# Input projection in wide halves, reordered VectorE and expert-loop steps, and a branch hint ahead of the loop, in a two-layer hybrid trunk

## The chip, the cores and the metric

One core of a Trainium2 chip. The metric is the device time of one execution in microseconds, the median of the runs shown. All weights stream from HBM during the run.

## The reference, cut to what matters

Two layers on 256 tokens of width 1024, in float32. Each is a mixer and a channel part:

```
proj = h @ w_in
q_a, lat, k_rope, q_idx, k_idx, w_idx, u_pool, q_c, k_c, v_c, gates = split(proj)
y_a = dsa_attention(rope(q_a), rope(k_rope) | lat @ w_uk, lat @ w_uv, indexer top 64 keys)
y_b = multiscale_pool(u_pool)
y_c = stick_breaking_attention(q_c, k_c, v_c)     # heads of 64, sums of log-sigmoids
merged = g_a * (y_a @ w_br_a) + g_b * (y_b @ w_br_b) + g_c * (y_c @ w_br_c)
x = x + gt1 * rmsnorm(merged @ w_out)
# layer 0: swiglu(h) with d_ff 2816;  layer 1: the top 2 of 8 experts, d_ff 1408 each
logits = h @ w_router;  out += combine[:, e] * swiglu(h, w_gate[e], w_up[e], w_down[e])
x = x + gt2 * rmsnorm(out)
```

The shifts, scales and gates of each layer come from a conditioning vector times `w_ada`.

## The kernel before, in words

**Products.** Every float32 operand of a large product is split into a high and a low part, and a product is three matmuls, high by high, low by high, high by low (`mm3`). The 256 tokens are TT = 2 tiles of P = 128, the width is KD = 8 chunks of 128 rows. For natural columns the tokens are the stationary operand and the weights move; for turned columns it is the other way round.

**Weights.** They come in slots of up to 1 MB (KD x 256 columns) through a ring of NS = 6 places, all issued from SP's queue in one fixed order (`mixer_slots`); in layer 0 quarters of the conditioning weights ("ada") stand in that order between the slots of the input projection. ScalarE copies a slot to its high part (`high_part`, L1390, into `wh` or `whx`, the place by `high_place`), then another engine subtracts to get the low part (`lower_part`, L629): GpSimd for mixer weights, in four pieces, VectorE in one piece for feed-forward and expert weights. `wait_split` is TensorE's wait for both. A slot may be refilled once the product that reads it is through.

**Mixer.** TensorE goes through the slots j = 0 to 19 of the input projection: 0 to 3 and 4 (the pool's) natural, 5 and 6 (q_c, k_c) turned, 7 (v_c) natural, 8 to 19 (gates) turned. Slot 3 is 84 columns wide, all others 256; each product of a slot fills half of a PSUM bank, and `JOBS` deals the banks. In layer 0 the very first slot is consumed piece by piece as the low parts come. After slot 7 stand the transposes, after 8 the indexer, after 9 latent and pool, and stick-breaking attention is spread over 10 to 16. VectorE has an order of its own for the same j: `sum_beside(j)` adds up conditioning rows (layer 0 alone), `choose_best(l, 1, n)` is n rounds of the top-64 selection of the second tile, `choose_mask` its end, `stick_positive` and `stick_softplus` the two VectorE steps of head j - 10. Then follow the branch products, `merge` (VectorE multiplies and adds, ScalarE makes the high half of each merged pair at L1594, VectorE the low half at L1839), and four output slots.

**Experts.** Layer 1's route is a product with `w_router` (8 columns), a transpose of the logits, and a selection on VectorE. `gather` collects up to 128 tokens of an expert by matmuls with a selection matrix `sel`; ScalarE and VectorE split the result (`gathered_raw`, `gathered_high`, `gathered_low`). A loop over E = 8 experts runs on each engine; on TensorE (L1329) it turns `sel`, loads the expert's token count and branches to a body for up to 128 tokens (`few_tokens`) or to one for more. With these inputs the second expert takes the long body, the seven others the short one, about 54.6 us each. The short body ends in the branch at L1337. The loop is made with a hint for its own back edge. VectorE makes the low parts of the expert's ring entries: `low_next(e, ...)` those of the next expert at an expert's end, `low_moe(i, e)` entry i at its place in the expert; `add_unit` (L1996) adds the expert's output, `select` (L1943) makes the next selection matrix.

## Time and profile before

| | |
|---|---|
| median of 3 runs | 1211.08 us (1209.78 to 1211.12) |
| the profiled execution's own time | 1209.36 us |
| its span, first to last instruction | 1207.4 us |
| TensorE's granted clock, mean | 0.953 |
| TensorE / VectorE / ScalarE / GpSimd busy | 92% / 67% / 55% / 28% |
| moved from and to HBM | 287 MB, 238 GB/s |

The profiled execution lies within the range of the timed ones. Busy shares are means over the span; the order in which waits end is in the timelines.

### The profile page before, as it was taken

The page shows a single profiled execution, that of the slowest core. Times are in us where ns is not written, and L with a number is a line of the kernel's source. Part 1 is how long each engine was busy: PE and PEld are TensorE (multiplying, and loading weights), DVE is VectorE, ACT ScalarE, POOL GpSimd, SP SyncE. Part 2 cuts the span into 40 slices and gives each one's busy share as a digit, 9 for nine tenths or more (in the row PEclk, how much of TensorE's full clock was granted, in tenths as well). Part 3 has the DMA queues.
Part 4 walks back from the last instruction along what each step waited for, and adds up shares of the span by engine and source line. Part 5 has one row for each costly group of instructions (what it writes and reads, how often), then busy time and mean ns, then how long its engine had stood idle before and what let it go on. Part 6 is the DMA issues. An engine that isn't in the chain of part 4 may idle for free.

```text
span 1207.4 us, 18116 instructions
## 1 busy us (share of the span) xinstructions
PE 1106.8 (92%) x7016; PEld 987.1 (82%) x7017; DVE 813.1 (67%) x847; ACT 664.8 (55%) x702; POOL 342.3 (28%) x293
## 2 busy tenths in 40 slices
PE   2699899889999998999998689799899999999996
PEld 2699889879988996998997468699787878787885
DVE  6585767768766876427227567544678797979796
ACT  2335565454332335356664557443568786868774
POOL 1678468841000003875768200000000000000000
PEclk8689899999998998899999879899999999999998
DMA  9987566349887886554344338555589898989882
GB/s 337 317 297 235 195 216 224 136 181 334 297 299 245 323 296 187 175 175 132 114 156 144 102 126 287 204 178 184 175 313 331 296 347 280 347 302 325 324 315 87
DMA packets 142460, 287.85 MB, mean 238 GB/s; under 512 B 10020, under 2 KB 69564, under 8 KB 142140
## 3 DMA queue, kind: packets, MB, share of 16 engines
q1 hardware_dynamic: 132476, 260.43, 62.8%
q0 software_dynamic: 6832, 26.22, 5.9%
q8 instruction: 48, 0.79, 0.3%
q10 hardware_dynamic: 3088, 0.28, 0.2%
q14 instruction: 16, 0.13, 0.0%
HBM read 285.86 MB, written 1.05 MB: 238 GB/s over the span
## 4 chain that ended last, share of the span: by engine, by line
PE 75%; DVE 11%; issue 4%; ACT 4%; DMA 3%; POOL 2%; DVEq 1%; SPq 0%; ACTq 0%; POOLq 0%
PE ps L840 73%; DVE acc L1704 3%; ACT wh L1390 2%; POOL wl L629 1%; DVE wl L629 1%; DMA ring<-in_w_up_moe 1%; DVE big L1996 1%; DMA ring<-in_w_down_dense 1%; DVE big L1864 1%; ACT xn L1577 1%; PE ps L1140 1%; DVE x L1880 1%; DMA bias<-in_b_ada 0%; PE ps L898 0%; DVE xn L1804 0%
## 5 line engine op out<-in xcount | busy, mean ns | idle before, releaser
L1390 ACT ACTIVATE wh<-ring 128x2048 fp32r<-128x2048 f32 (+3 forms) x146 | 264.9, 1825 | 166.5 <-DMA ring<-in_w_up_dense 34.1
L629 POOL TENSOR_TENSOR wl<-ring,wh 128x512 fp32r<-128x512 f32 (+2 forms) x224 | 300.2, 1375 | 142.4 <-ACT wh L1390 134.9
L840 PE MATMUL ps<-hTh,wl 128*128 128x256 f32 x976 | 274.8, 282 | 0.0
L629 DVE TENSOR_TENSOR wl<-ring,wh 128x2048 fp32r<-128x2048 f32 (+1 forms) x90 | 193.9, 2177 | 63.4 <-ACT wh L1390 63.2
L840 PE MATMUL ps<-hTh,wh 128*128 128x256 f32 x760 | 217.7, 286 | 3.6 <-DVE hTl L1684 2.1
L629 DVE TENSOR_TENSOR wl<-ring,whx 128x2048 fp32r<-128x2048 f32 (+2 forms) x90 | 182.0, 2047 | 52.4 <-ACT whx L1390 52.4
L840 PE MATMUL ps<-hTl,wh 128*128 128x256 f32 x760 | 214.8, 283 | 0.0
L1390 ACT ACTIVATE whx<-ring 128x2048 fp32r<-128x2048 f32 (+2 forms) x90 | 154.1, 1721 | 69.3 <-DMA ring<-in_w_down_dense 31.2
L840 PEld LDWEIGHTS ps<-hTh,wl 128*128 128x128 f32 x976 | 187.3, 192 | 0.0
L800 POOL TENSOR_SCALAR var<-ss 128x1 f32<-128x1 f32 (+1 forms) x17 | 4.5, 267 | 548.8 <-ACT xn L1357 548.7
L840 PEld LDWEIGHTS ps<-hTh,wh 128*128 128x128 f32 x760 | 146.8, 193 | 7.2 <-issue 6.9
L840 PEld LDWEIGHTS ps<-hTl,wh 128*128 128x128 f32 x760 | 146.8, 193 | 0.1
L1704 DVE SCALAR_TENSOR_TENSOR acc<-ring,cond,acc 128x1024 f32<-128x1024 f32 x84 | 122.8, 1461 | 7.1 <-DMA ring<-in_w_ada 4.9
L840 PE MATMUL ps<-wl,xgh 128*128 128x512 f32 (+1 forms) x336 | 126.1, 375 | 0.0
L840 PE MATMUL ps<-wl,hidh 128*128 128x512 f32 x286 | 112.4, 393 | 0.0
L840 PE MATMUL ps<-wh,hTh 128*128 128x256 f32 (+2 forms) x256 | 84.7, 331 | 15.6 <-DVE hTl L1839 6.7
L840 PE MATMUL ps<-wh,hTl 128*128 128x256 f32 (+2 forms) x256 | 83.6, 327 | 0.0
L840 PE MATMUL ps<-wl,hTh 128*128 128x256 f32 (+2 forms) x256 | 83.5, 326 | 0.0
L840 PE MATMUL ps<-wh,xgh 128*128 128x512 f32 (+1 forms) x196 | 76.4, 390 | 4.2 <-issue 4.2
L840 PE MATMUL ps<-wh,xgl 128*128 128x512 f32 (+1 forms) x196 | 74.0, 378 | 2.2 <-issue 2.2
L840 PE MATMUL ps<-whx,hidh 128*128 128x512 f32 x182 | 72.6, 399 | 1.7 <-DVE wl L629 1.7
L840 PE MATMUL ps<-whx,hidl 128*128 128x512 f32 x182 | 71.3, 392 | 0.0
(259 smaller groups left out, 2108.6 us busy)
## 6 DMA issues: line engine op xcount, KB each, us to landing
ring<-in_w_down_moe SPq DMA_DIRECT2D x40, 1024.0 KB, 5.0
ring<-in_w_in SPq DMA_DIRECT2D x38, 1024.0 KB, 5.2
ring<-in_w_gate_moe SPq DMA_DIRECT2D x32, 1024.0 KB, 7.1
ring<-in_w_up_moe SPq DMA_DIRECT2D x32, 1024.0 KB, 5.2
ring<-in_w_ada SPq DMA_DIRECT2D x24, 1024.0 KB, 7.4
ring<-in_w_ada POOLq DMA_DIRECT2D x24, 1024.0 KB, 7.6
ring<-in_w_gate_moe SPq DMA_DIRECT2D x16, 768.0 KB, 4.5
ring<-in_w_up_moe SPq DMA_DIRECT2D x16, 768.0 KB, 4.5
```

What stands on the lines that cost most here:

```text
L629: last = eng.tensor_tensor(low_of(key)[:, c], ring[:, slot(key), c], high_of(key)[:, c].bitcast(F32), ALU.subtract)
L800: pool.tensor_scalar(v, ss[:, n, t:t + tiles], EPS, None, ALU.add).then_inc(var_done, tiles)
L840: return pe.matmul(o, a, b, start=start, stop=stop, **kw)
L1140: last = pe.transpose(ps[:, 2, r * P:(r + 1) * P], hid[:, r * P:(r + 1) * P], ident)
L1390: act.activation(high_of(key), ring[:, slot(key), 0:width(key)], ACT.Copy).then_inc(high, 1)
L1577: last = act.activation(s, s, ACT.Exp, bias=nmax[:, l, t, i:i + 1], accum_out=psum_exp[:, l, t, i:i + 1])
L1704: last = dve.scalar_tensor_tensor(out=o, in0=w[:, kk, :], scalar=cond[:, k:k + 1], in1=o, op0=ALU.mult, op1=ALU.add)
L1864: i = dve.tensor_tensor(resid[:, t, c], src, gtg[g][:, c], ALU.mult)
L1880: dve.scalar_tensor_tensor(out=x[:, t, :], in0=resid[:, t, :], scalar=rstd[:, n, t:t + 1], in1=x[:, t, :], op0=ALU.mult, op1=ALU.add).then ...
L1996: dve.scalar_tensor_tensor(out=o, in0=ps[:, 4 + b, :], scalar=comb[:, t, bass.ds(e, 1)], in1=o, op0=ALU.mult, op1=ALU.add).then_inc(free[4 ...
```

## The change

It has these parts.

1. **Natural columns in three groups.** Slots 0 to 3, 6 and 7 of the input projection become three groups of 512, 512 and 340 columns (84 and v_c's 256), each in two slots that hold half the rows (k = 0 to 3, then 4 to 7), with one PSUM bank for each token tile. q_c and k_c are slots 4 and 5. The first slot of a group is free for refill at a count `half_used`. The first two slots of layer 0 are consumed by pieces. ScalarE copies a bank per tile; both rotations that were due after slots 2 and 3 wait for slot 3.
2. **VectorE's order at j = 10 and 11.** Two rounds of the selection and the mask go behind the positive part of head 1, the sum for slot 12 behind its soft-plus.
3. **Output slots.** The low part of the fourth is made by VectorE behind the merge, the high part of the second has a place of its own, and that of the third is made one pair later.
4. **Route.** The hidden state is stationary and `w_router` moves, so that the logits come out by token; the copy and transposes go.
5. **Gather and experts.** Gathered halves are counted one by one, on ScalarE and on TensorE; the turned selection doesn't wait for them. Entry 3's low part is made at the end of the expert before. TensorE loads the next expert's token count at the end of an expert.
6. **Branch hint.** A hint at a place executed once, directly ahead of the loop, names the branch that closes the short body.

```diff
-    W_IN_SLOTS = [(0, 256), (256, 256), (512, 256), (768, C_U - 768), (C_U, 256), (C_QC, 256),
-                  (C_KC, 256), (C_VC, 256)] + [(C_G + 256 * j, 256) for j in range(3 * D // 256)]
+    NATURAL = {1: [(0, 512)], 3: [(512, 512)], 7: [(1024, C_QC - 1024), (C_VC, 256)]}
+    IN_HALF = {0: (1, 0), 1: (1, 1), 2: (3, 0), 3: (3, 1), 6: (7, 0), 7: (7, 1)}
+    TURNED = {4: C_QC, 5: C_KC}
...
-        return ("vector" if key[0] in ("gate", "up", "down") else "gpsimd",)
+        return ("vector" if key[0] in ("gate", "up", "down") or key[0] == "out" and key[2] == 3 else "gpsimd",)
+    PIECEWISE = [("in", 0, 0), ("in", 0, 1)]
...
-            return SPLITS.index(key) % NP
+            return NP if key[0] == "out" and key[2] == 1 else SPLITS.index(key) % NP
...
-                last.then_inc(gathered, 1)
+                    if k % 4 == 3:
+                        last.then_inc(gathered, 1)
...
+                        if (kind, ch) == ("gate", 0):
+                            pe.wait_ge(xg_ready, 2 * e + h + 1)
...
                 last_down()
+                pe.reg_load(tokens_here, tokens_of[0:1, bass.ds(e + 1, 1)])
...
+                        group, h = IN_HALF[j]
+                        w = sum(n for _, n in NATURAL[group])
+                        wt = pair_tile(("in", l, j), w, KH)
+                        for t in range(TT):
...
+                            for kk in range(KH):
+                                k = KH * h + kk
...
+                                last = mm3(bank("in", l, group, t)[:, 0:w], tokens(k, slice(t * P, (t + 1) * P)), [x[:, kk, :] for x in wt], k == 0, k == KD - 1)
...
-                        last = mm(bank("route", l)[0:E, 0:T], wroute[:, k, :], hraw[:, k // 2, (k % 2) * T:(k % 2 + 1) * T], k == 0, k == KD - 1)
+                        for t in range(TT):
+                            at = (k % 2) * T + t * P
+                            last = mm(bank("route", l)[:, t * E:(t + 1) * E], hraw[:, k // 2, at:at + P], wroute[:, k, :],
+                                      k == 0 and t == 0, k == KD - 1 and t == TT - 1, skip_group_check=True)
...
+                    tokens_here = pe.alloc_register("tokens_here")
+                    pe.reg_load(tokens_here, tokens_of[0:1, 0:1])
+                    ahead = pe.mark_branch_hint_location()
                     with nc.Fori(0, E, engines=[pe.engine], hint_back_edge=True) as e:
-                        pe.wait_ge(xg_ready, e + 1)
...
-                        pe.br_cond(has_few(pe, e), on_true="pe_few_tokens", on_false="pe_many_tokens")
+                        pe.br_cond(pe.snap(tokens_here) <= P, on_true="pe_few_tokens", on_false="pe_many_tokens")
                         with nc.body("pe_few_tokens", valid_engines=[pe.engine]):
                             few_tokens(e)
-                            pe.br("pe_expert_end")
+                            pe.br("pe_expert_end").branch_hint(ahead)
...
-                    if m == 1:
+                    if m == 2:
                         high_part(("out", l, 2))
...
-                    if j > 10:
+                    if j == 11:
+                        choose_best(l, 1, TOPK // 8 - 6)
+                        choose_mask(l, 1)
+                    if j > 11:
                         sum_beside(j + 1)
                     if 10 <= j < 10 + HC:
                         stick_softplus(l, j - 10)
                     if j == 10:
                         pooled_low(l)
-                        choose_best(l, 1, TOPK // 8 - 3)
-                        choose_mask(l, 1)
+                        choose_best(l, 1, 3)
+                    if j == 11:
+                        sum_beside(12)
...
                 merge(l)
+                lower_part(dve, "vector", ("out", l, 3))
...
+                    low_moe(3, 0)
                     with dve.Fori(0, E) as e:
...
                         select(e + 1)
-                        low_moe(3, e)
...
-                        low_next(e, 2)
+                        low_next(e, 2, 3)
```

**TensorE's entry to the expert loop.** Before (L1329 the loop's head, L1332 the turned selection, L650 the load and test of the token count, L1334 the branch to a body, L840 the products):

```order
L1329 UNCONDITIONAL_BRANCH [waits bank_emptied2]
L1329 BRANCH_PREFETCH_HINT
L1329 ISA
L1332 MATMUL ps<-cst,sel 128x128 [waits gathered_tokens_ready]
L1332 MATMUL ps<-cst,sel 128x128
L650 ISA
L650 TENSOR_LOAD tokens_of
L650 ISA x2
L1334 COMPARE_AND_BRANCH
L1128 ISA
L595 ISA [waits sigmoid_done]
L840 MATMUL ps<-wh,xgh 128x512 [waits weights_low_parts_by_vector]
```

After, with L1370 the new hint, L1371 the loop's head, L1375 the branch and L861 the products:

```order
L1369 TENSOR_LOAD tokens_of [waits bank_emptied2]
L1370 BRANCH_PREFETCH_HINT
L1371 UNCONDITIONAL_BRANCH
L1371 BRANCH_PREFETCH_HINT
L1373 MATMUL ps<-cst,sel 128x128 x2
L1375 COMPARE_AND_BRANCH
L1153 ISA
L1156 ISA [waits sigmoid_done]
L607 ISA [waits gathered_tokens_ready]
L861 MATMUL ps<-wh,xgh 128x512 [waits weights_low_parts_by_vector]
```

The load of the token count has left the loop's head for a place in front of it, the wait for the gathered tokens has moved from the turned selection to the first product, and one more hint stands ahead of the jump and of the loop's own hint.

**VectorE at j = 10 and 11, layer 0.** Before, from the last round of the selection (L1763, L1764) on, with its mask (L1770 to L1773), the positive part (L1779) and soft-plus (L1786) of heads 1 and 2, and sums of conditioning rows (L1702, L1704):

```order
L1764 MATCH_REPLACE xn<-top,xn 128x256
L1763 MAX top<-xn 128x8
L1764 MATCH_REPLACE xn<-top,xn 128x256
L1770 TENSOR_SCALAR xn<-xn 128x256
L1772 TENSOR_TENSOR xn<-xn,cst 128x128
L1773 TENSOR_SCALAR xn<-xn 128x256
L1779 TENSOR_SCALAR multi<-ps 128x384
L1702 TENSOR_SCALAR acc<-ring,cond 128x1024
L1704 SCALAR_TENSOR_TENSOR acc<-ring,cond,acc 128x1024
L1786 TENSOR_TENSOR pT<-multi,pT 128x384
L1779 TENSOR_SCALAR multi<-ps 128x384
```

After, where the same steps are L1810 and L1811, L1817 to L1820, L1826, L1833, and L1749 and L1751:

```order
L1811 MATCH_REPLACE xn<-top,xn 128x256
L1826 TENSOR_SCALAR multi<-ps 128x384
L1810 MAX top<-xn 128x8
L1811 MATCH_REPLACE xn<-top,xn 128x256
L1810 MAX top<-xn 128x8
L1811 MATCH_REPLACE xn<-top,xn 128x256
L1817 TENSOR_SCALAR xn<-xn 128x256
L1819 TENSOR_TENSOR xn<-xn,cst 128x128
L1820 TENSOR_SCALAR xn<-xn 128x256
L1833 TENSOR_TENSOR pT<-multi,pT 128x384
L1749 TENSOR_SCALAR acc<-ring,cond 128x1024
L1751 SCALAR_TENSOR_TENSOR acc<-ring,cond,acc 128x1024
```

The positive part of head 1 now stands two rounds earlier, and its soft-plus ahead of the sum instead of behind it.

**VectorE at the end of an expert.** Before: the low part of the next expert's third entry (L629), then the four sums of this expert (L1996), of which two are shown:

```order
L1981 COMPARE_AND_BRANCH
L626 ISA
L629 TENSOR_TENSOR wl<-ring,wh 128x2048
L1981 UNCONDITIONAL_BRANCH
L2217 REGISTER_ALU
L1996 REGISTER_ALU
L1996 SCALAR_TENSOR_TENSOR big<-ps,comb,big 128x512
L2217 REGISTER_ALU
L1996 SCALAR_TENSOR_TENSOR big<-ps,comb,big 128x512
```

After, with L641 the low parts and L2041 the sums:

```order
L2027 COMPARE_AND_BRANCH
L638 ISA
L641 TENSOR_TENSOR wl<-ring,wh 128x2048
L638 REGISTER_ALU
L641 TENSOR_TENSOR wl<-ring,whx 128x2048
L2027 UNCONDITIONAL_BRANCH
L2268 REGISTER_ALU
L2041 REGISTER_ALU
L2041 SCALAR_TENSOR_TENSOR big<-ps,comb,big 128x512
```

A second low part, that of the fourth entry, from `whx`, now stands ahead of the sums.

## Rows read from the trace of the kernel before

**Rows 1.** The page: busy time by engine, and the chain that ended last.

```profile
...
PE 1106.8 (92%) x7016; PEld 987.1 (82%) x7017; DVE 813.1 (67%) x847; ACT 664.8 (55%) x702; POOL 342.3 (28%) x293
...
PE 75%; DVE 11%; issue 4%; ACT 4%; DMA 3%; POOL 2%; DVEq 1%; SPq 0%; ACTq 0%; POOLq 0%
...
```

**Rows 2.** TensorE's waits: us in total, times, longest.

```profile
...
PE ps L1332 <- DVE xgl L1989: 5.0, 1, 5.0
PE ps L840 <- POOL wl L629: 3.8, 2, 3.4
...
PE ps L840 <- DVE pT L1786: 3.2, 1, 3.2
...
```

**Rows 3.** Stretches: us; busy (x) of PE, PEld, DVE, ACT, POOL; clock, DMA share, GB/s.

```profile
482.30:501.30 19.00, 18.96 (x145) 18.76 (x146) 3.14 (x9) 5.96 (x12) 15.37 (x16) 0.90 0.49 168
501.30:506.40 5.10, 5.10 (x49) 5.10 (x47) 4.22 (x4) 2.40 (x2) 5.10 (x5) 1.00 0.65 206
506.40:509.90 3.50, 3.50 (x18) 3.50 (x18) 3.43 (x5) 2.11 (x2) 3.39 (x4) 0.51 0.51 159
509.90:530.80 20.90, 20.90 (x179) 20.90 (x179) 6.78 (x13) 7.21 (x6) 17.39 (x15) 1.00 0.55 175
145.80:154.80 9.00, 9.00 (x35) 8.18 (x36) 3.60 (x4) 5.11 (x6) 2.29 (x2) 0.50 0.63 223
649.50:653.20 3.70, 3.66 (x9) 2.93 (x10) 3.67 (x4) 1.46 (x3) 3.70 (x3) 0.54 0.89 335
653.20:672.90 19.70, 19.70 (x87) 16.14 (x87) 8.76 (x7) 5.58 (x5) 14.67 (x12) 1.00 0.51 161
1034.30:1088.80 54.50, 53.20 (x263) 44.79 (x263) 45.88 (x35) 41.80 (x40) 0.00 (x0) 1.00 0.92 318
```

**Rows 4.** Timeline around slot 8, layer 0: start, us, engine, line, idle before.

```profile
...
95.61 22.12 POOL L629 TENSOR_TENSOR wl<-ring,wh 128x512 fp32r<-128x512 f32 x16 [3.67 <-ACT wh L1390]
...
102.85 0.37 PE L840 MATMUL ps<-hTh,wh 128*128 128x256 f32 x1
...
```

**Rows 5.** Timeline of VectorE before the soft-plus of head 1, layer 0.

```profile
...
142.04 2.17 DVE L1704 SCALAR_TENSOR_TENSOR acc<-ring,cond,acc 128x1024 f32<-128x1024 f32 x1
144.14 1.61 DVE L1786 TENSOR_TENSOR pT<-multi,pT 128x384 f32<-128x384 f32 x1
...
```

**Rows 6.** Timeline at the merge's end, layer 1.

```profile
...
640.10 6.80 POOL L629 TENSOR_TENSOR wl<-ring,wh 128x512 fp32r<-128x512 f32 x4 [2.91 <-ACT wh L1390]
...
645.58 1.91 ACT L1390 ACTIVATE wh<-ring 128x2048 fp32r<-128x2048 f32 x1 [5.56 <-PE ps L840]
...
648.04 1.35 DVE L1839 TENSOR_TENSOR hTl<-pT,hTh 128x512 fp32r<-128x512 f32 x1 [2.29 <-ACT hTh L1594]
...
```

**Rows 7.** Timeline at the head of an expert, VectorE, then TensorE.

```profile
...
1095.35 6.69 DVE L629 TENSOR_TENSOR wl<-ring,whx 128x2048 fp32r<-128x2048 f32 x3
...
1088.81 0.49 PE L840 MATMUL ps<-wh,xgh 128*128 128x512 f32 x1 [0.54 <-issue]
...
1097.68 0.50 PE L840 MATMUL ps<-whx,xgh 128*128 128x512 f32 x1 [0.35 <-DVE wl L629]
...
```

**Rows 8.** Timeline of small products, and of ScalarE behind the gather.

```profile
...
24.70 3.58 PE L840 MATMUL ps<-cst,acc 128*128 128x1 f32 x16 [5.83 <-DVE acc L1704]
...
683.15 5.67 PE L840 MATMUL ps<-big,wroute 128*8 128x256 f32 x16 [0.78 <-DVE big L1675]
689.49 0.26 PE L1315 MATMUL ps<-cst,rot 8*128 8x8 f32 x2 [0.67 <-DVE rot L1893]
...
701.68 2.91 ACT L1405 ACTIVATE big<-ps,modc 128x128 f32<-128x128 f32 x8 [8.45 <-PE ps L840]
...
```

**Rows 9.** The closing branch, a hole in expert 3, instruction packets: ns min/median/max.

```profile
...
L1337 PEldq COMPARE_BRANCH  x7: 195/195/5989, 761.4 to 1196.0; - x7
...
873.20 0.39 PE L840 MATMUL ps<-wh,xgl 128*128 128x512 f32 x1 [2.20 <-issue]
...
q8 instruction: 48, 0.79, 0.3%
...
```

More of the change, by code:

```diff
@@ L599, in width @@
             if key[0] == "in":
-                return KD * W_IN_SLOTS[key[2]][1]
+                return KH * sum(w for _, w in NATURAL[IN_HALF[key[2]][0]]) if key[2] in IN_HALF else KD * 256
             if key[0] == "out":
@@ L711, in _ @@
                     d = sp.dma_start(place(s, D, 2), quarter_rows(l, j, key[3]))
+                elif kind == "in" and j in TURNED:
+                    d = columns(s, w_in[l], TURNED[j], 256)
                 elif kind == "in":
-                    d = columns(s, w_in[l], *W_IN_SLOTS[j])
+                    group, h = IN_HALF[j]
+                    total, at = sum(w for _, w in NATURAL[group]), 0
+                    for c0, w in NATURAL[group]:
+                        if at > 0:
+                            d.then_inc(loaded[s], 16)
+                        d = sp.dma_start(place(s, total, KH)[:, :, at:at + w],
+                                         w_in[l][KH * P * h:KH * P * (h + 1), c0:c0 + w].rearrange("(k p) n -> p k n", p=P))
+                        at += w
                 elif kind == "br":
```

134 lines of the change are left out of this document (77 added, 57 removed).

## The prediction

> **What bounds the kernel now.** I read four views, from coarse to fine. The table of busy times and the chain by engine [rows 1] say that TensorE is busy for 92% of the span and is 75% of the chain that ended last: this is a kernel in which TensorE is nearly always the last to arrive, so an edit is worth what it takes out of TensorE's own time line, and nothing else. Next TensorE's waits [rows 2], to see the holes that are left; then stretches of the span with their granted clock [rows 3], since half clock (1.2 GHz, printed as 0.50) costs a busy engine as much as a hole; last the single instructions around each place that the change touches.
>
> **The base.** All sums are made against the profiled execution, 1209.36 us. The median of the timed runs, 1211.08, lies 1.7 above it, and I add 1.7 at the end.
>
> **1. Input projection, layer 1.** It fills 19.00 + 5.10 + 3.50 + 20.90 = 48.5 us [rows 3], four stretches without a hole. In them are 384 matmuls: 336 of 256 columns and 48 of 84. At full clock the 256-wide ones come every 20.90 / 179 = 0.117 us, the 84-wide ones every 5.10 / 49 = 0.104, and 512-wide ones, in the output projection, every 19.70 / 87 = 0.226 [rows 3]. So 84 columns cost nearly as much as 256: that small, a matmul pays for its weight load, which takes the same time whatever follows. The change leaves the 96 turned ones alone and makes 96 of 512 and 48 of 340 columns of the other 288. Nothing shows 340 columns: between the bounds 0.117 (256) and 0.226 (512), nearer the first, by columns 0.155. New sum: 96 x 0.226 + 48 x 0.155 + 96 x 0.117 = 40.4; plus 1.9 for the cold start (19 us at 0.90 [rows 3]), which stays, plus 0.9 for restarts and for GpSimd's low parts coming late once or twice (it is at work in nearly all of these stretches): 43.2. The clock also fell right behind the 84-wide stretch (3.50 us at 0.51, half of it lost [rows 3]); no such stretch is left, so I count that as gone. **-5.3**; if the fall stays -3.6, if 340 columns cost as much as 512, -1.7.
>
> Here a rule of the Trainium skill speaks against the change: "TensorE: Matmul & The Clock Gate", section "Back-to-back issue gap", gives a warm gap of columns / 2.4 plus 2.5 ns, so 37.5 ns for 84 columns, 109 for 256, 216 for 512. As an estimate by that formula the same columns in half as many matmuls save 0.3 us and this term would be some -2. The trace disagrees at 84 columns, with 0.104 us.
>
> **2. Input projection, layer 0.** TensorE's work shrinks as much, but here it is fed late. The next slot behind the eight is slot 8: its low part runs on GpSimd from 95.61, released by ScalarE's high part, in four pieces of 22.12 / 16 = 1.38 us, so to about 101; TensorE takes it at 102.85 [rows 4]. Its load stands on SP's queue behind a load of conditioning weights, which waits for VectorE, and the change moves neither. So TensorE gets there early and waits: at most 1.9 us come through, less what a restart at half clock costs. Both ends: -6 (supply follows, as in layer 1), +3 (GpSimd, which now has a whole low part where it had a third for slot 3, and VectorE's rotation of the index queries, now behind half a group, come later than that). I take **-1.0**, next to what the slot's low part allows.
>
> **3. VectorE's order at slots 10 and 11.** TensorE waits 3.2 us for the soft-plus of head 1 [rows 2]. VectorE did a sum of conditioning rows first (142.04, 2.17 us) and the soft-plus at 144.14 [rows 5]. Now the two last rounds of the selection and its mask stand where the sum stood, the sum behind. The positive part is ready before those rounds, so the soft-plus can start when they end, about 141.3, and is over before TensorE has finished what it does until 142.6. The wait is gone: -3.2. Behind it lie 9.00 us at 0.50 [rows 3]; counted as gone too, 4.0 of the 4.5 they lost. **-7.2**, between -3.2 (the fall stays) and -7.7. What is late next is the sum, by the 0.6 us of the soft-plus; TensorE's slot 12 covers it. Layer 1 has no sum there: nothing.
>
> **4. End of the merge.** ScalarE's high part of the second output slot waits for the last branch product (645.58, idle 5.56), and only behind it comes the high half of the first merged pair; so VectorE, idle 2.29 us, starts the low half at 648.04 [rows 6]. With a place of its own that high part is made earlier, and VectorE goes on at 645.75. TensorE waits 1.1 us, not 3.4. GpSimd's low part of the first output slot ends at 646.9 [rows 6], so that it is no bound. -2.3 here; the same rows stand in layer 0 around 230, -2.7. In layer 1 alone the wait was followed by 3.70 us at 0.54 [rows 3]: -1.7 if gone. The fourth output slot's low part moves from GpSimd to VectorE behind the merge (2.2 us for 2,048 columns [rows 7]), under output products: nothing, up to +2 if the first feed-forward slot, queued behind it on VectorE, comes late. **-6.7**.
>
> **5. Route and first gather.** The routing product has twice as many matmuls, 32 of 8 columns for 16 of 256. The 16 took 5.67 us; the nearest small ones, of one column, cost 3.58 / 16 = 0.224 each [rows 8], so 32 x 0.224 = 7.2, +1.5. The copy and the two transposes behind it go (TensorE idle 0.67 at 689.49 [rows 8], the transposes themselves 0.26): -0.9. The gather's first half now releases ScalarE: it started at 701.68 with eight pieces, 2.91 us [rows 8], and half of them fit under the second half of the gather. TensorE waited 5.0 for the last low half [rows 2]; now for the first half only: -2.5, between 0 and -5.0. **-1.9** in all with the route.
>
> **6. Head of each expert.** Between the turned selection and the first product TensorE has 0.54 us of pure issue, for the load of the token count [rows 7]; the load goes to the end of the expert before, under waits. The low part of the fourth slot, wanted at 1097.68 after a wait of 0.35, moves ahead of the four sums. But the fifth slot's is not sooner than before (1095.35 + 2 x 2.23 = 1099.8), and TensorE now stops there. Saved 0.55 at each of five boundaries in the steady run, 0.5 at the two before: **-3.7**. Ends: 0 (VectorE alone sets the pace), -6.
>
> **7. Instruction fetch.** In the third expert TensorE stands 2.20 us in mid-product with nothing to wait for [rows 9]; the nearest cause is the queue that brings instructions, 48 packets in the run [rows 9]. The change takes 564 instructions out ahead of the loop, so block borders fall elsewhere. I count the hole as gone: **-2.2**, 0 if it only moves.
>
> **8. The hint.** The branch that closes the short body took 5,989 ns once and 195 ns in the median [rows 9]: 5.8 us to gain, at the first short expert. The new hint stands directly ahead of the loop, and the loop's own hint is issued two instructions later. If only the latest counts, the new one is lost. Nothing in the trace shows two hints in a row; ends 0 and -5.8; I take **0**, since the loop's hint would be the later one.
>
> Sum: -5.3 - 1.0 - 7.2 - 6.7 - 1.9 - 3.7 - 2.2 = -28.0, so 1181.4 for a profiled execution and **1183** for the median.
>
> **The rivals.**
> - *Supply decides.* Layer 0's head gains nothing or loses 3, the wait taken away in term 3 comes back as a wait for GpSimd or for a load, and its half clock stays (4.0). For it: both queues have the same work left in less time. Against: TensorE waits for GpSimd for 3.8 us only [rows 2]. 1183 + 1 + 3 + 4 = 1191. Chance 0.17.
> - *The hint holds.* 1183 - 5.8 = 1177. For it: the saving is in plain sight. Against: the order of the two hints. 0.12.
> - *VectorE sets the pace of the experts*, terms 6 and part of 4 void: 1183 + 3.7 + 4 = 1191. Against: it is busy 46 of 54.5 us in each [rows 3]. 0.08.
> - *Streams, not weight loads, set the pace*, the rule above: both heads give about 3 less, 1189. Against: the 84-wide rows. 0.03.
> - *Slower: the loop's code is fetched anew.* If the shifted borders make every closing branch of the short body cost what the first did, six more experts pay 5,989 - 195 ns: 35 us, 1183 + 35 = 1218. It decides from five of them on (5 x 5.8 = 29 is more than the gain). For it: the price stands there once [rows 9]. Against: 48 instruction packets in all, and a median of 195 ns over seven [rows 9]. 0.03.
>
> The Trainium skill, "Runtime: NRT & Kernel Launch", section "Instruction fetch mechanics", says that a taken branch to a target outside the fetched window stalls for a fetch. By that rule, read with the small window that the page gives in general, every expert would already pay; the trace agrees for one branch in seven, with the 5,989 ns.
>
> **How the numbers follow.** The forecast keeps 0.57. Its own ends: terms 1, 3 and 4 with half clock that stays are 7 worse, term 2 up to 5 better. The range reaches to the two rivals at 1191 and the one at 1177, with a little for their own spread: 1172 to 1195. A measurement of this kernel tells about 0.2%, 2.4 us, from no change. Every case but the last lies far below that, so faster 0.95; a mixture near nothing 0.02; slower 0.03.
>
> **What would show it.** Right: no 84-wide rows and some 270 matmuls fewer; no half clock where slot 3 was; no wait of TensorE for the soft-plus; waits for the low half of the merge of about 1 us; first product of an expert right behind the turned selection; in the closing branch's row one long instance again (hint lost) or none (hint holds). Wrong: a wait for GpSimd's low part over 3 us in front of slot 8, half clock in front of slot 12 as before, or more than one closing branch over 1 us. The forecast as a whole fails if terms 3 and 4 show their waits gone and the same time spent at half clock.

## The result, and the profile after

The changed kernel took 1197.38 us in the median of 4 runs (1193.73 to 1199.89) beside 1210.52 for the kernel before: a ratio of 0.9889, interval 0.986 to 0.9919. Timed a second time on another occasion, unchanged, it took 1192.6 (6 runs, 1189.72 to 1196.22) beside 1211.0, a ratio of 0.9844 (0.9813 to 0.9875). So it is faster by 13 to 19 us, where 28 had been forecast. The range ended at 1195: the first median lies outside it, the second inside.

The profiled execution took 1193.73 us. That of the kernel before, 1209.36 us, lies 0.4 us below the fastest of its timed runs, and not within their range. The page (busy times; granted clock in 40 slices; chain):

```profile
...
span 1191.8 us, 17586 instructions
...
PE 1091.3 (92%) x6742; PEld 967.0 (81%) x6743; DVE 821.6 (69%) x849; ACT 666.2 (56%) x706; POOL 336.9 (28%) x285
...
PEclk9998999979999998999999779899999999999998
...
PE 70%; DVE 11%; POOL 6%; ACT 4%; issue 4%; DMA 4%; DVEq 0%; SPq 0%; ACTq 0%; POOLq 0%
...
```

TensorE has lost 15.5 us of busy time against [rows 1], 274 matmuls fewer, and the chain has a new member, GpSimd with 6% where it had 2%. TensorE's waits (us in total, times, longest) say where it comes in:

```profile
...
PE ps L861 <- POOL wl L641: 13.3, 10, 4.2
...
PE ps L1373 <- issue: 8.0, 2, 6.9
...
PE ps L934 <- ACT vc L1556: 5.4, 1, 5.4
...
PE ps L861 <- DVE xgl L2035: 2.5, 1, 2.5
...
PE ps L861 <- DVE hTl L1886: 2.4, 2, 1.4
PE ps L861 <- DVE wl L641: 1.8, 5, 0.5
...
PE ps L861 <- DVE pT L1833: 0.6, 1, 0.6
...
```

The wait for GpSimd's low parts was 3.8 us in two pieces [rows 2]; it is 13.3 in ten. The wait for the soft-plus of head 1 is gone (the 0.6 us left stand at head 2), that for the first gather went from 5.0 to 2.5, as forecast. Stretches (us; busy (x) of PE, PEld, DVE, ACT, POOL; clock, DMA share, GB/s), the first being the whole input projection of layer 1:

```profile
478.70:521.20 42.50, 40.69 (x241) 36.36 (x242) 19.31 (x29) 17.96 (x23) 38.03 (x34) 1.00 0.55 176
638.10:643.60 5.50, 5.45 (x24) 4.43 (x24) 5.43 (x6) 1.76 (x3) 5.50 (x4) 1.00 0.95 358
643.60:654.30 10.70, 6.08 (x27) 4.45 (x25) 9.51 (x4) 3.91 (x3) 10.70 (x6) 1.00 0.58 187
654.30:658.80 4.50, 4.50 (x13) 3.58 (x14) 0.00 (x0) 0.00 (x0) 1.68 (x1) 0.62 0.06 22
145.80:155.10 9.30, 8.72 (x66) 7.85 (x66) 6.19 (x4) 7.01 (x8) 8.68 (x6) 1.00 0.93 308
```

The first row is 42.5 us at full clock where [rows 3] have 48.5. The last, the stretch behind the soft-plus, is at full clock. In the third, 10.7 us of the output projection, TensorE is busy for 6.1.

Cut into stages by the first instruction of each in TensorE's timeline, in us (layer 0, then layer 1). Two short stretches of normalization, 4.88 and 5.61 us before and 5.40 and 5.33 after, and the last product are left out:

| stage | before | after | after, 2nd trace | forecast |
|---|---|---|---|---|
| up to layer 0's first projection matmul | 41.66 | 42.22 | 42.41 | 0 |
| to the pool's product (head of layer 0) | 79.08 | 79.66 | 79.79 | -1.0 |
| to the branch products | 85.65 | 78.90 | 78.82 | -7.2 |
| branch products, up to the first output product | 25.45 | 23.12 | 23.12 | -2.7 |
| output products and residual | 27.82 | 32.52 | 32.53 | 0 |
| feed-forward of layer 0 | 212.16 | 211.53 | 210.07 | 0 |
| input projection, layer 1 | 48.50 | 42.52 | 42.54 | -5.3 |
| attention, layer 1 | 93.13 | 93.31 | 93.33 | 0 |
| branch products | 25.60 | 23.64 | 23.64 | -2.3 |
| output products and norm | 28.72 | 34.04 | 35.04 | -1.7 |
| route and first gather | 29.66 | 26.11 | 25.44 | -1.9 |
| experts, up to the last product | 488.86 | 482.87 | 483.32 | -5.9 |

The two rows of output products stand out: +4.7 and +5.3 us. Together with the branch rows ahead of them, the part that was forecast at -6.7 came to +5.7. The difference, 12.4 us, is what the profiled execution is over its sum (1193.73, where 1181.4 had been worked out); the other parts were right in sum, though not each by itself.

What happens there, in layer 1 (GpSimd, VectorE, TensorE; start, us, engine, line, idle before):

```profile
...
637.42 6.85 POOL L641 TENSOR_TENSOR wl<-ring,whx 128x512 fp32r<-128x512 f32 x4
644.23 10.00 POOL L641 TENSOR_TENSOR wl<-ring,wh 128x512 fp32r<-128x512 f32 x4
...
646.45 6.67 DVE L641 TENSOR_TENSOR wl<-ring,wh 128x2048 fp32r<-128x2048 f32 x2
...
638.15 0.47 PE L861 MATMUL ps<-wh,hTh 128*128 128x512 f32 x1 [1.41 <-DVE hTl L1886]
...
654.28 0.50 PE L861 MATMUL ps<-wh,hTh 128*128 128x512 f32 x1 [4.19 <-POOL wl L641]
...
```

TensorE starts on the merged pairs after a wait of 1.41 us, as forecast (3.38 before). But GpSimd needs 10.00 us for the four pieces of the third slot's low part. While it works VectorE makes two low parts, of the fourth output slot and of the first expert's first entry, at 3.3 us each; nowhere near as fast as the 2.23 of [rows 7]. TensorE stands 4.19 us at 654.28 and runs the next 4.5 us at a mean clock of 0.62. In layer 0 VectorE makes one low part at that place, not two, and TensorE's wait is 2.12 us.

### The profile page after: what moved, and what is told of

It is laid out like the page before. It is cut to its first block, busy times and chain, and to the rows that moved or that the text cites. A ratio compares the mean times of both kernels' runs of the same rounds, so it can differ in the third digit from the quotient of the medians.

```text
span 1191.8 us, 17586 instructions
## 1 busy us (share of the span) xinstructions
PE 1091.3 (92%) x6742; PEld 967.0 (81%) x6743; DVE 821.6 (69%) x849; ACT 666.2 (56%) x706; POOL 336.9 (28%) x285
## 4 chain that ended last, share of the span: by engine, by line
PE 70%; DVE 11%; POOL 6%; ACT 4%; issue 4%; DMA 4%; DVEq 0%; SPq 0%; ACTq 0%; POOLq 0%
PE ps L861 68%; POOL wl L641 6%; DVE acc L1751 4%; ACT wh L1433 2%; DVE wl L641 2%; DVE big L2041 1%; DMA ring<-in_w_in 1%; DMA ring<-in_w_gate_dense 1%; DMA ring<-in_w_br_b 1%; DMA ring<-in_w_down_dense 1%; PE ps L1167 1%; PE ps L919 1%; DVE big L1911 0%; DMA bias<-in_b_ada 0%; ACT big L1407 0%
## 5 line engine op out<-in xcount | busy, mean ns | idle before, releaser
L1433 ACT ACTIVATE wh<-ring 128x2048 fp32r<-128x2048 f32 (+2 forms) x144 | 261.6, 1825 | 179.5 <-PE ps L861 37.8
L641 POOL TENSOR_TENSOR wl<-ring,wh 128x512 fp32r<-128x512 f32 (+2 forms) x208 | 280.7, 1384 | 130.8 <-ACT wh L1433 123.8
L861 PE MATMUL ps<-hTh,wl 128*128 128x256 f32 x976 | 273.4, 280 | 0.0
L641 DVE TENSOR_TENSOR wl<-ring,wh 128x2048 fp32r<-128x2048 f32 (+1 forms) x92 | 200.9, 2207 | 57.5 <-ACT wh L1433 57.5
L641 DVE TENSOR_TENSOR wl<-ring,whx 128x2048 fp32r<-128x2048 f32 (+2 forms) x90 | 182.6, 2048 | 52.8 <-ACT whx L1433 52.7
L861 PE MATMUL ps<-hTh,wh 128*128 128x256 f32 x760 | 215.7, 284 | 3.5 <-DVE hTl L1731 1.7
L861 PE MATMUL ps<-hTl,wh 128*128 128x256 f32 x760 | 212.8, 280 | 0.0
L1433 ACT ACTIVATE whx<-ring 128x2048 fp32r<-128x2048 f32 (+2 forms) x92 | 158.0, 1726 | 67.9 <-DMA ring<-in_w_gate_dense 30.3
L861 PEld LDWEIGHTS ps<-hTh,wl 128*128 128x128 f32 x976 | 186.4, 191 | 0.0
L861 PEld LDWEIGHTS ps<-hTh,wh 128*128 128x128 f32 x760 | 145.0, 191 | 6.9 <-issue 4.5
L861 PEld LDWEIGHTS ps<-hTl,wh 128*128 128x128 f32 x760 | 145.6, 192 | 0.1
L1751 DVE SCALAR_TENSOR_TENSOR acc<-ring,cond,acc 128x1024 f32<-128x1024 f32 x84 | 123.1, 1465 | 8.6 <-DMA ring<-in_w_ada 6.5
L861 PE MATMUL ps<-wl,xgh 128*128 128x512 f32 (+1 forms) x336 | 126.1, 375 | 0.0
L861 PE MATMUL ps<-wl,hidh 128*128 128x512 f32 x286 | 112.6, 394 | 0.0
L861 PE MATMUL ps<-wh,xgh 128*128 128x512 f32 (+1 forms) x196 | 76.7, 391 | 2.7 <-DVE xgl L2035 2.5
L861 PE MATMUL ps<-wh,hTh 128*128 128x512 f32 (+1 forms) x144 | 57.6, 400 | 18.8 <-POOL wl L641 10.3
L861 PE MATMUL ps<-wh,xgl 128*128 128x512 f32 (+1 forms) x196 | 74.1, 378 | 0.0
L861 PE MATMUL ps<-whx,hidh 128*128 128x512 f32 x182 | 72.5, 398 | 0.5 <-DVE wl L641 0.5
L861 PE MATMUL ps<-whx,hidl 128*128 128x512 f32 x182 | 71.5, 393 | 0.0
L861 PEld LDWEIGHTS ps<-wl,xgh 128*128 128x128 f32 x336 | 63.8, 190 | 8.5
L830 POOL DMA_DIRECT2D ring<-in_w_ada x24 | 17.2, 719 | 166.3 <-DVE acc L1751 166.3
```

Of the source, the lines that this page charges most:

```text
L641: last = eng.tensor_tensor(low_of(key)[:, c], ring[:, slot(key), c], high_of(key)[:, c].bitcast(F32), ALU.subtract)
L830: pool.dma_start(place(SLOT[n], D, 2), quarter_rows(*key[1:])).then_inc(loaded[LANDED[n]], 16)
L861: return pe.matmul(o, a, b, start=start, stop=stop, **kw)
L1433: act.activation(high_of(key), ring[:, slot(key), 0:width(key)], ACT.Copy).then_inc(high, 1)
L1751: last = dve.scalar_tensor_tensor(out=o, in0=w[:, kk, :], scalar=cond[:, k:k + 1], in1=o, op0=ALU.mult, op1=ALU.add)
```

## Experiments

Each was timed beside the kernel before; ratios are to that kernel. Experiments 1 to 4 were measured together, then 5 to 8, then 9 to 12. The changed kernel itself stands in the first of these measurements, at 0.9844. Stages and waits are read from one trace of each kernel.

**1. The changed kernel once more.** No edit.

> The changed kernel once more, unchanged, for a second trace and more times. If its spread (1193.7 to 1199.9 in four runs) comes from a thing that changes from run to run, this trace differs from the first in one or two places by some 2 to 6 us, and not a little everywhere. Theory: the first closing branch of the short body (7.4 us in the first trace) and the waits in front of the output slots vary. Rival: half clock falls at other places. Median expected 1195 to 1199.

Measured: 1192.6 us, ratio 0.9844, below the 1195 to 1199 that were expected. Its second trace is the fourth column of the table: all stages that differ from before differ alike in both traces. It also shows a place that is not steady: the wait in layer 0's head. In the first trace TensorE stood 5.4 us among the transposes, in the second 5.1 us ahead of the last half of the third column group, with the same sum. The feed-forward of layer 0, which the change doesn't touch, moved from 206.1 to 212.2 us over the fourteen traces of this study, and the head of layer 0 took 79.0 to 79.9 us in nine of them and 81.3 to 82.9 in five. So the spread is made at least in part by these stages, and little by the first closing branch, which was 7.41 and 6.79 us.

**2. Without the hint.**

```diff
-                    ahead = pe.mark_branch_hint_location()
...
-                            pe.br("pe_expert_end").branch_hint(ahead)
+                            pe.br("pe_expert_end")
```

> The changed kernel without the branch hint ahead of the loop. If the loop's own hint replaces it, nothing changes: the first closing branch stays at 6 to 7.4 us and the time within 0.2% of the changed kernel. Rival: the hint does harm, since that branch took 5.99 us before the change and 7.41 after it: then the branch is back at about 6.0 us and the time 1.4 us lower. If the hint helped somewhere, the time rises by up to 6.

Measured: 1192.19 us, ratio 0.9845 (0.9815 to 0.9875), the same as with it. The first closing branch took 5.75 us. Before the change it was 5.99; in the five traces with the hint ahead of the loop's own it was 7.41, 6.79, 6.63, 6.95 and 6.07, in the six others without it 5.75, 6.02, 6.49, 6.30, 6.50 and 6.37. On average the branch is 0.6 us longer with the hint, but the ranges overlap. So the hint at this place doesn't take the wait away, and nothing of it shows in the time.

**3. VectorE waits for GpSimd.**

```diff
                 merge(l)
+                dve.wait_ge(low["gpsimd"], LOWER_NO[("gpsimd", ("out", l, 2))])
                 lower_part(dve, "vector", ("out", l, 3))
```

> The changed kernel with one wait more: VectorE starts the low part of the fourth output slot only when GpSimd has finished that of the third. Theory (the two engines slow one another when both make low parts): GpSimd's four pieces of the third slot take 5.1 to 6.9 us in place of 10.0 in layer 1, TensorE's wait of 4.19 us ahead of the third output slot falls below 1.5, that of 2.12 us in layer 0 below 1, and the time falls by 3 to 5 us. Rival (GpSimd is late because it makes three slots back to back, whatever VectorE does): both waits stay within 0.7 us and the time is the same.

Measured: 1184.17 us, ratio 0.9783 (0.9749 to 0.9817), 8.4 us under the changed kernel. One wait more makes the kernel faster. The same rows (GpSimd, VectorE, TensorE):

```profile
...
640.90 5.96 POOL L641 TENSOR_TENSOR wl<-ring,wh 128x512 fp32r<-128x512 f32 x4
...
644.32 1.29 POOL L641 TENSOR_TENSOR wl<-ring,wh 128x512 fp32r<-128x512 f32 x1
...
646.90 4.49 DVE L641 TENSOR_TENSOR wl<-ring,wh 128x2048 fp32r<-128x2048 f32 x2 [3.71 <-POOL wl L641]
...
646.92 0.50 PE L861 MATMUL ps<-wh,hTh 128*128 128x512 f32 x1 [0.16 <-POOL wl L641]
...
```

GpSimd's four pieces take 5.96 us in place of 10.00, VectorE's two low parts 4.49 in place of 6.67, and TensorE's wait at the third slot is 0.16 us. The 5.96 us are not all spent alone: the first two pieces still run beside VectorE's last low halves of the merge and take 1.74 and 1.75 us, and the last two, one of which is the second line, take 1.29 each. The output rows of the table become 28.96 and 28.28, 9.3 us less than in the first trace of the changed kernel. That is more than the 3 to 5 us expected: the two waits give 6.0 of it (2.12 to 0.14 in layer 0, 4.19 to 0.16 in layer 1), and the half clock that stood behind them, 0.62 over 4.5 us in layer 1, is gone too. The rival, that GpSimd is late because it makes three slots back to back, is refuted: it makes the same three.

**4. The two engines exchange slots.**

```diff
-        return ("vector" if key[0] in ("gate", "up", "down") or key[0] == "out" and key[2] == 3 else "gpsimd",)
+        return ("vector" if key[0] in ("gate", "up", "down") or key[0] == "out" and key[2] == 2 else "gpsimd",)
...
-                lower_part(dve, "vector", ("out", l, 3))
+                lower_part(dve, "vector", ("out", l, 2))
```

> The changed kernel with the low part of the third output slot made by VectorE and that of the fourth by GpSimd. Both theories expect TensorE's wait ahead of the third slot to go (VectorE has it done about 650 in layer 1, when TensorE is about to ask); the theory of contention expects GpSimd's pieces of the fourth slot to take over 2 us each while VectorE works, but that slot has 5 us more time. Time 3 to 6 us lower than the changed kernel; with a wait ahead of the fourth slot instead, 0 to 2.

Measured: 1183.84 us, ratio 0.9773 (0.9743 to 0.9802). The output rows are 28.54 and 27.84. GpSimd's four pieces, now of the fourth slot, took 8.58 us: 2.79 and 3.33 for the two beside VectorE's low parts, over 2 as expected, and 1.28 each for the two behind them. Nobody waited for them. The time, 8.8 us under the changed kernel, fell by more than the 3 to 6 expected, as in experiment 3.

**5. The loop without its own hint, so that the new one is the last given.**

```diff
-                    with nc.Fori(0, E, engines=[pe.engine], hint_back_edge=True) as e:
+                    with nc.Fori(0, E, engines=[pe.engine], hint_back_edge=False) as e:
```

> The changed kernel with the loop's own back-edge hint switched off, so that the hint ahead of the loop is the last one given before the first closing branch. Theory (the latest hint replaces an earlier one): the first closing branch falls from 6.6 to 7.4 us to below 2, and what the loop's own hint was good for is lost at each back edge, which the trace will price. Rival (a hint given 60 us before its branch is worth nothing): the first closing branch stays at 5.7 us or more.

Measured: 1199.14 us, ratio 0.9903 (0.9864 to 0.9941), so some 7 us slower than with both. The changed kernel was not timed beside this one, but experiment 7 was, which is as fast as the changed kernel, and all six of its runs (1186.95 to 1195.93) are below all six here (1196.56 to 1205.79). The closing branch, the loop's back edge (ns min/median/max), and TensorE's holes:

```profile
...
L1378 PEldq COMPARE_BRANCH  x7: 169/169/354, 755.5 to 1191.4; - x7
...
L1371 PEldq COMPARE_BRANCH  x8: 76/210/6004, 756.1 to 1191.7; - x8
...
763.37 0.37 PE L861 MATMUL ps<-hTh,wl 128*128 128x256 f32 x1 [5.57 <-issue]
...
867.66 0.66 PE L1373 MATMUL ps<-cst,sel 128*128 128x128 f32 x2 [6.59 <-issue]
...
```

The first closing branch is down to 354 ns at most. The theory of replacement holds in that: as the last one given, the hint works, 60 us ahead of its branch. But it brings nothing. TensorE stands 5.57 us two matmuls into the next body (763.37), and the back edge, now without a hint, costs 6,004 ns once (867.66). In both holes the profile shows nothing that TensorE waits for, and packets of the instruction queue start in them (759.4 and 760.5 in the first, 865.1 in the second). So they read as waits for instructions: the one at the closing branch has moved, and a second one has been added.

**6. The hint inside the short body,** given in each short expert, behind the loop's own.

```diff
+                            ahead = pe.mark_branch_hint_location()
                             few_tokens(e)
                             pe.br("pe_expert_end").branch_hint(ahead)
```

> The changed kernel with the hint at the start of the short body in place of ahead of the loop, so that it is given in each short expert and after the loop's own. Theory: the first closing branch falls from 6.8 us to below 2, time 4 to 6 us lower, less what the back edges lose, up to 0.5 us at each of 7. Rival (the wait is not one for a prefetch): the branch takes 5.7 us or more as without a hint, and the time is that of the kernel without the hint.

Measured: 1199.92 us, ratio 0.9903 (0.9866 to 0.994), again with all six runs above those of experiment 7. The first closing branch took 339 ns, and the picture is that of experiment 5: 5.57 us in the many-token body, and 6.64 us once at a later head (918.49), behind a back edge of 7.45 us where up to 0.5 had been expected. Ahead of that back edge the loop's own hint had been followed by the new one. Both expectations on the time were wrong: it is neither lower nor unchanged.

**7. ScalarE copies first,** in layer 0's head.

```diff
-                    if j < 10:
+                    if j == 7:
+                        high_after(("in", l, 6))
+                    if j < 10 and j != 6:
                         high_after(key)
```

> The changed kernel with ScalarE's copies of the third column group ahead of its high part for slot 9, whose load it waits for. Theory (layer 0's head is held by ScalarE standing at that load, not by GpSimd): TensorE's wait of 5.4 us among the transposes goes, but it then waits for GpSimd's low part of slot 8, ready about 101, so slot 8 starts 1 to 2 us sooner; time 1 to 3 us lower. Rival (the loads themselves hold it): slot 8 starts where it did, the wait only moves; time the same.

Measured: 1192.99 us, ratio 0.984 (0.9803 to 0.9877), no difference. ScalarE, then TensorE:

```profile
...
97.20 0.24 ACT L1554 ACTIVATE natP<-ps 128x84 f32<-128x84 f32 x1 [1.35 <-PE ps L861]
...
98.81 1.91 ACT L1433 ACTIVATE wh<-ring 128x2048 fp32r<-128x2048 f32 x1 [1.09 <-DMA ring<-in_w_in]
...
97.88 0.82 PE L934 MATMUL ps<-cst,natP 128*128 128x128 f32 x6
102.26 0.55 PE L861 MATMUL ps<-hTh,wh 128*128 128x256 f32 x1 [3.56 <-issue]
...
100.91 1.25 POOL L641 TENSOR_TENSOR wl<-ring,wh 128x512 fp32r<-128x512 f32 x1
...
```

The copies run as soon as the group is done and the transposes start at 97, but slot 8 starts at 102.26, after a hole of 3.56 us. The rival's sign came about: the wait only moves. The last line is the last of GpSimd's four pieces of slot 8's low part. It ends at 102.16, 0.1 us before TensorE starts, and not at 101 as expected.

**8. The part on the output slots alone,** in the kernel before: the three edits of part 3 of the change.

> The kernel before with only the change's part on the output slots: low part of the fourth by VectorE behind the merge, own high place for the second, high part of the third one pair later. The prediction gave this part -6.7 us. Theory of contention: TensorE starts on the merged pairs about 2.5 us sooner in each layer, then waits 2 to 5 us for GpSimd's low part of the third slot; time between 2 us lower and 6 us higher than the kernel before. If the prediction's term was right by itself: 5 to 8 us lower.

Measured: 1211.47 us (12 runs), ratio 1.0018 (0.9985 to 1.005): no gain, between 2 us lower and 6 us higher, where the prediction had -6.7. TensorE's waits:

```profile
...
PE ps L840 <- POOL wl L629: 9.8, 6, 4.2
...
```

They hold the 2.12 and 4.18 us ahead of the third output slot, the same as in the changed kernel. The branch rows are 23.12 and 23.63, the output rows 30.95 and 33.69.

**9. The wide halves alone,** in the kernel before.

> The kernel before with the input projection's wide halves alone. By the first trace of the change this part gives -5.8 us in layer 1 and nothing or 1 to 2 us lost in layer 0's head (slots done 6.4 us sooner, then a wait for ScalarE or GpSimd and half clock). Theory: 3 to 6 us lower than before. Rival (the layer-0 head pays for more than it showed): same time as before. The prediction's terms 1 and 2 were -6.3.

Measured: 1199.26 us (12 runs), ratio 0.9915 (0.9883 to 0.9947), 6 to 14 us faster. By its stages layer 1's head gave -4.8 (43.68), layer 0's start and head +1.4, and the loop -2.3 as the hole in the third expert is gone: -5.7. The timed gain is larger; the untouched feed-forward stage, 206.8 us here and 212.2 before, would make up the difference, and whether that is chance or the change was not separated.

**10. VectorE's order alone,** in the kernel before.

> The kernel before with VectorE's new order at j = 10 and 11 alone (in layer 0 and layer 1). Theory: TensorE's wait of 3.2 us ahead of slot 13 and the half clock behind it go, 5 to 7.5 us lower, the half clock being more than half of it. Rival (half clock falls anyway at that place): 2.5 to 3.5 us lower.

Measured: 1204.83 us (12 runs), ratio 0.9956 (0.993 to 0.9982), 2 to 8.5 us faster. The stage fell from 85.65 to 78.97 us. The stretch behind the soft-plus (columns as above):

```profile
145.00:155.00 10.00, 9.31 (x72) 8.43 (x72) 6.31 (x4) 7.46 (x9) 9.51 (x7) 1.00 0.92 315
```

It is at full clock, where [rows 3] have nine microseconds at 0.50. All traces say the same: in the four with VectorE's old order TensorE waits 2.8 to 3.2 us and the nine microseconds behind are at 0.50 to 0.62, and in the ten with the new order there is no wait and the clock is 1.00. So the half clock there hung on the wait. Of the 6.7 us 3.2 are the wait and some 3.5 clock. The time alone would also allow the rival's 2.5 to 3.5 us.

**11. Gather by halves, fourth entry, early token count alone,** in the kernel before.

> The kernel before with the gather by halves, the low part of entry 3 and the early load of the token count alone, without the hint and with the old route. Theory: 2.5 to 3 us at the first gather and 0.5 to 0.7 at each of seven later heads, so 6 to 8 us lower; the hole of 2.2 us in the third expert may stay, as the instructions ahead of the loop are as many as before. Rival (VectorE sets the experts' pace): 2 to 3 us lower, from the gather alone.

Measured: 1204.32 us (12 runs), ratio 0.9939 (0.9912 to 0.9967), 4 to 10.6 us faster. The gather stage is 26.15 us instead of 29.66, a little more than expected, and the loop 485.88 instead of 488.86, a little less than the 3.5 us or more expected of seven heads. The hole of the third expert stays, 2.61 us:

```profile
...
869.18 0.63 PE L840 MATMUL ps<-wh,xgh 128*128 128x512 f32 x1 [2.61 <-issue]
...
```

**12. Exchange of slots, copies first, no hint, together.**

> The changed kernel with the low part of the third output slot by VectorE and of the fourth by GpSimd, ScalarE's copies of the third column group first, and no hint. It should be as low_swapped, 1181 to 1185 us beside a kernel before at 1210, or 1 us below it for the hint; if the hint costs nothing in the timed runs either, just the same.

Measured: 1181.78 us (1179.87 to 1186.24), ratio 0.976 (0.9723 to 0.9796). Not to be told from experiments 3 and 4, whose intervals overlap it, and the best of both kernels and all variants by its median.

## Why the prediction was wrong, point by point

**The step that failed is term 4,** and in it this clause: "The fourth output slot's low part moves from GpSimd to VectorE behind the merge (2.2 us for 2,048 columns [rows 7]), under output products: nothing". Everything ahead of that clause came about: the wait at the first output product fell from 3.38 to 1.41 us in layer 1 and from 3.37 to 1.03 in layer 0, and the branch stages are 2.3 and 2.0 us shorter. But the moved low part had been costed by its own length, and its neighbour was not asked. Two engines that both subtract from the ring to make low parts get in one another's way. Piece by piece in layer 1 of the changed kernel:

```profile
...
645.93 1.75 POOL L641 TENSOR_TENSOR wl<-ring,wh 128x512 fp32r<-128x512 f32 x1
...
646.45 3.39 DVE L641 TENSOR_TENSOR wl<-ring,wh 128x2048 fp32r<-128x2048 f32 x1
...
647.65 3.31 POOL L641 TENSOR_TENSOR wl<-ring,wh 128x512 fp32r<-128x512 f32 x1
...
649.76 3.35 DVE L641 TENSOR_TENSOR wl<-ring,wh 128x2048 fp32r<-128x2048 f32 x1
...
650.93 3.30 POOL L641 TENSOR_TENSOR wl<-ring,wh 128x512 fp32r<-128x512 f32 x1
...
```

Alone a GpSimd piece takes 1.29 us and a VectorE part 2.29 (experiment 3); here both VectorE parts and the last two pieces take 3.3 to 3.4. Their ends alternate, at 647.68, 649.84, 650.96, 653.11 and 654.23, so VectorE ends 2.15 us behind GpSimd and GpSimd 1.12 behind VectorE, each a little less than its length alone. They take turns, instruction by instruction, and the cost is about the sum. Before the change there was hardly any such overlap: VectorE's next low part started at 664.41, and GpSimd was done at 665.34. Experiment 3 shows the cause, -8.4 us for a wait that keeps them apart; experiment 4 shows it by another way; and experiment 8 shows that the part alone brings nothing.

The Trainium skill, "SBUF — State Buffer", section "SBUF: two separate sides", has the rule: of the engines only VectorE and GpSimd share a port pair, as an exclusive lock held for a whole instruction, and a VectorE operation with two SBUF inputs competes for it with a GpSimd operation that reads SBUF. The trace agrees, with the ends that alternate and the 3.31 us against 1.29. The prediction's own rows held a first sign: GpSimd's pieces take 6.80 / 4 = 1.70 us beside VectorE's merge [rows 6], against a mean of 1.38 in [rows 4].

**A smaller part of term 4** was too large by itself. With the engines kept apart the four output and branch stages give -3.0 us (experiment 3) or -3.9 (experiment 4), not -6.7. The two branch stages hold -3.7 of it; what the output stages gave or lost besides was not taken apart. In layer 0 that stage took 27.8 us in two kernels with the old output slots and 29.4 in two others, so that 1.6 us there tell nothing.

**Term 1, layer 1's head, -5.3:** right, -6.0. The 340-wide matmuls came every 0.15 to 0.16 us, 0.155 had been taken. How the 6.0 splits is less sure than it seemed. In experiments 8 and 10, which have the old slots, the same stage took 46.3 us, without the fall of the clock behind the 84-wide matmuls; before and in experiment 11 it took 48.5. So that fall comes and goes between kernels that do the same work in this stage, for a reason that no run shows, and the wide halves as such give 3.8, where the prediction had -3.6 without the clock. The rest of the 6.0 came with the fall that the trace before happened to have. The formula that the prediction takes from the Trainium skill, "TensorE: Matmul & The Clock Gate", section "Back-to-back issue gap", is given there for an isolated matmul, and the section says that it under-counts at few columns, where the weight loads are not in it. So it did not speak against the change. The trace agrees, with 0.104 us at 84 columns [rows 3], and the rival built on the formula fell.

**Term 2, layer 0's head, -1.0:** +0.6, and 0.6 more ahead of it. The slots are done 6.4 us sooner, and all of it is waited away:

```profile
...
93.37 1.91 ACT L1433 ACTIVATE wh<-ring 128x2048 fp32r<-128x2048 f32 x1 [5.38 <-DMA ring<-in_w_in]
99.01 1.91 ACT L1433 ACTIVATE wh<-ring 128x2048 fp32r<-128x2048 f32 x1 [3.72 <-DMA ring<-in_w_in]
100.83 0.22 ACT L1554 ACTIVATE natP<-ps 128x84 f32<-128x84 f32 x1
...
95.36 21.96 POOL L641 TENSOR_TENSOR wl<-ring,wh 128x512 fp32r<-128x512 f32 x16 [4.24 <-ACT wh L1433]
...
101.47 1.51 PE L934 MATMUL ps<-cst,natP 128*128 128x128 f32 x6 [5.41 <-ACT vc L1556]
102.63 0.56 PE L861 MATMUL ps<-hTh,wh 128*128 128x256 f32 x1
...
```

(ScalarE, GpSimd, TensorE.) ScalarE stands 3.72 us at the load of slot 9 with the copies of the third group behind it in its queue, and TensorE's transposes wait for these copies. Experiment 7 took that away, and slot 8 started 0.4 us sooner, no more: the low part of slot 8 is the bound, as the prediction had named it. But its end was worked out wrongly. "About 101" took the mean of sixteen pieces, 1.38 us, for the first four. In the kernel before, those four were (VectorE, then GpSimd's second and fourth):

```profile
...
96.31 3.91 DVE L1704 SCALAR_TENSOR_TENSOR acc<-ring,cond,acc 128x1024 f32<-128x1024 f32 x2 [1.97 <-DMA ring<-in_w_ada]
...
96.85 2.29 POOL L629 TENSOR_TENSOR wl<-ring,wh 128x512 fp32r<-128x512 f32 x1
...
101.35 1.27 POOL L629 TENSOR_TENSOR wl<-ring,wh 128x512 fp32r<-128x512 f32 x1
...
```

The two middle pieces, beside VectorE's sums of conditioning rows, took 2.29 and 2.28 us, and the low part ended at 102.62. TensorE had taken the slot at 102.85, so 0.2 us could come through and not 1.9. That reads as the same contention as in term 4, though no run took the sums away, and the prediction's mean hid it. Half clock for 7 us from inside the wait on made it a small loss. As this stage moves by up to 3.9 us between traces, +0.6 says no more than that there was no gain.

**Term 3, VectorE's order, -7.2:** right, -6.8 in the trace, and -6.7 alone.

**Term 5, route and gather, -1.9:** -3.6. The gather alone gave -3.5 in experiment 11, where -2.5 had been taken. The route, forecast at +0.6, gave nothing in the first trace: from its first matmul to the count products it took 7.77 us where it was 8.99, but the count products then took 3.39 instead of 2.38, at half clock. Its 32 small matmuls took 5.30 us in all, where 7.2 had been taken from the one-column rows. In the second trace the stage was 0.7 us shorter again.

**Terms 6 and 7, the experts, -5.9:** -6.0. The heads are as described: no idle time between the turned selection and the first product, and the wait now at the fifth entry.

```profile
...
1073.36 0.38 PE L1373 MATMUL ps<-cst,sel 128*128 128x128 f32 x2
1073.71 0.49 PE L861 MATMUL ps<-wh,xgh 128*128 128x512 f32 x1
...
1085.36 0.51 PE L861 MATMUL ps<-whx,xgh 128*128 128x512 f32 x1 [0.38 <-DVE wl L641]
...
```

The hole in the third expert is gone in the change. It is also gone in experiment 9, and it was 2.20 and 2.61 us in experiments 10 and 11; but it was missing in experiment 8 too, where the program ahead of the loop is as long as before. In the three traces that have the hole a packet of the instruction queue starts with it (870.7, 860.8 and 866.6 us), but in experiment 8 one starts at 872.9 in the same expert and TensorE stands 0.39 us at most. So the place of the blocks is not all of it, and the -2.2 was right with a reason that is not shown in full.

**Term 8, the hint, 0:** right, and for its reason: experiments 5 and 6 show that the hint given last is the one that works.

```profile
...
L1378 PEldq COMPARE_BRANCH  x7: 181/181/7406, 752.4 to 1180.4; - x7
...
```

One long instance, 7,406 ns, and 181 in the median, against 5,989 and 195 [rows 9]. The rival "the hint holds" falls in an unexpected way. Experiments 5 and 6 let it hold, and the kernel was some 7 us slower each time. The rival in which each closing branch pays is refuted with the same row, and "supply decides" came true at the place it named for layer 0's head alone, for 1.2 us. Its 1191 is the number nearest to what was measured, but by luck: the supply that did decide was that of the third output slot, which no rival named. That VectorE sets the experts' pace did not show.

**What stays open:** the timed gain of the wide halves alone (10 us, at least 6) is larger than its stages show, and the feed-forward of layer 0 varied by 6 us in traces of kernels that don't differ there, being longest, 212.16 us, in the trace before.

## What to carry to other kernels

When work moves from GpSimd to VectorE, or the reverse, price it with both engines' rows while they run side by side, and look at what the other one is doing at the new place: here two subtractions beside one another cost about their sum, and a wait that kept them apart was worth 8 us. Price a piece by the pieces at that place and not by the mean of a long group: a mean of 1.38 us hid two pieces of 2.3. A wait taken away on the critical engine is worth its length plus the half clock behind it, if the suppliers can follow; where the next supply is already at its own pace, the gain ends there. A hint that removes a stall at one branch can leave the wait for the code behind it, so it has to be judged by the time and not by the branch.

## What the runs showed of the hardware

Low parts by GpSimd and VectorE at the same time: 3.3 us for a GpSimd piece of 128x512 and 3.4 for a VectorE part of 128x2048, against 1.29 and 2.29 alone, the two engines ending by turns. Beside VectorE's sums of conditioning rows a GpSimd piece took 2.29 us. TensorE's granted clock was 0.50 to 0.62 over the nine microseconds behind a wait of about 3 us in four traces, and 1.00 there in ten traces without the wait. A branch hint given last before its branch brought that branch from 6 or 7 us to 0.35 us, 60 us later, and a hint followed by another left it at 6.07 to 7.41; the next 5.57 us hole followed within a microsecond or two. One wait instruction added to the changed kernel made it 8.4 us faster.
